# Two column tiles of the array for the two output halves of an expert's down projection

**Profile.** One profiled execution on the slowest core, in us unless ns is written; L12 is line 12 of the kernel. 1 busy time (PEld: TensorE's weight loads), 2 busy tenths in 40 slices (PEclk: granted clock), 3 DMA queues, 4 the chain that ended last, 5 costly groups with the idle time before them and its releaser, 6 DMA issues.

```text
span 1456.4 us, 19191 instructions
## 1 busy us (share of the span) xinstructions
PE 1385.2 (95%) x5606; PEld 881.2 (61%) x5606; DVE 1048.0 (72%) x1369; ACT 842.8 (58%) x1073; POOL 285.2 (20%) x290
## 2 busy tenths in 40 slices
PE   7999999999759999999999999999999999999990
PEld 5888888888645555555555555555555555555540
DVE  5755555554668788788788788788788787787854
ACT  5433322332266676676676676676677677676741
POOL 0000000000032232232232232222221121133211
PEclk9999999999879999999999999999999999999995
DMA  8532323333369999999999999999999999999944
GB/s 284 217 100 87 100 87 99 88 110 122 145 250 365 409 414 412 409 410 406 407 411 415 414 407 414 412 409 412 405 406 410 407 410 404 415 413 417 399 157 174
DMA packets 73809, 459.82 MB, mean 316 GB/s; under 512 B 11200, under 2 KB 11200, under 8 KB 57280
## 3 DMA queue, kind: packets, MB, share of 16 engines
q1 hardware_dynamic: 68512, 451.23, 78.6%
q0 software_dynamic: 5280, 8.40, 1.7%
HBM read 453.63 MB, written 10.81 MB: 319 GB/s over the span
## 4 chain that ended last, share of the span: by engine, by line
PE 92%; DVE 2%; issue 1%; ACT 1%; DMA 1%; POOL 1%; POOLq 0%; DVEq 0%; SPq 0%; ACTq 0%
PE bank L662 33%; PE y_ps L686 31%; PE bank L513 14%; PE y_ps L513 6%; PE bank L585 3%; PE bank L651 3%; PE bank L674 1%; PE bank L530 0%; PE bank L607 0%; DMA gu_raw<-in_xT 0%; DVE resid L1205 0%; DMA gu_raw<-y_rows 0%; POOL rst L497 0%; PE y_ps L596 0%; ACT w_hi L826 0%
## 5 line engine op out<-in xcount | busy, mean ns | idle before, releaser
L1128 DVE TENSOR_TENSOR w_lo_r<-gu_raw,w_hi 128x1024 fp32r<-128x1024 f32 x512 | 594.4, 1218 | 125.5 <-ACT w_hi L826 125.2
L826 ACT ACTIVATE w_hi<-gu_raw 128x1024 fp32r<-128x1024 f32 x512 | 505.6, 1047 | 134.5 <-PE bank L662 87.2
L686 PE MATMUL y_ps<-dn_raw,b_sp 128*64 128x512 f32 x1024 | 453.1, 595 | 0.7 <-ACT b_sp L837 0.7
L662 PE MATMUL bank<-w_hi,xs 128*128 128x512 f32 x1024 | 415.6, 406 | 3.5 <-DVE w_lo_r L1128 1.8
L662 PE MATMUL bank<-w_lo_r,xs 128*128 128x512 f32 x1024 | 401.7, 392 | 0.0
L686 PEld LDWEIGHTS y_ps<-dn_raw,b_sp 128*64 128x64 f32 x1024 | 135.0, 137 | 284.8 <-issue 284.0
L662 PEld LDWEIGHTS bank<-w_hi,xs 128*128 128x128 f32 x1024 | 192.6, 188 | 98.3 <-issue 52.6
L662 PEld LDWEIGHTS bank<-w_lo_r,xs 128*128 128x128 f32 x1024 | 193.1, 189 | 37.3
L436 POOL DMA_INDIRECT y_rows<-arena,sca_idx x64 | 74.0, 1156 | 567.5 <-issue 506.8
L843 ACT ACTIVATE arena<-y_ps 64x512 f32<-64x512 f32 x64 | 37.8, 590 | 164.8 <-PE y_ps L686 164.5
L513 PE MATMUL bank<-dn_raw_r,arena_r 128*128 128x512 f32 x320 | 125.5, 392 | 0.0
(11 more groups left out here) (174 smaller groups left out, 1355.7 us busy)
## 6 DMA issues: line engine op xcount, KB each, us to landing
gu_raw<-in_w_gate SPq DMA_DIRECT2D x64, 2048.0 KB, 20.5
gu_raw<-in_w_up SPq DMA_DIRECT2D x64, 2048.0 KB, 20.1
dn_raw<-in_w_down SPq DMA_DIRECT2D x128, 1024.0 KB, 15.1
arena<-in_w_in SPq DMA_DIRECT2D x56, 512.0 KB, 3.6
gu_raw<-y_rows SPq DMA_DIRECT2D x4, 1024.0 KB, 7.9
arena<-in_w_out SPq DMA_DIRECT2D x7, 512.0 KB, 3.3
gu_raw<-in_xT SPq DMA_DIRECT2D x4, 512.0 KB, 7.3
resid<-in_x SPq DMA_DIRECT2D x1, 2048.0 KB, 8.0
```

What stands on the lines that cost most here:

```text
L662: last = pe.matmul(bank[b], xs[:, s, u * UC + c, :], part[:, k % RING, c * FE:(c + 1) * FE], start=(u == 0 and c == 0 and part is w_hi), s ...
L686: last = pe.matmul(bank[4 + h][0:CAP, :], hidT[:, c, :], dn_raw[:, s, c * D + h * HALF:c * D + (h + 1) * HALF], start=(c == 0), stop=(c == ...
L826: act.activation(w_hi[:, k % RING, :], gu_raw[:, 2 * s + half, u * UC * FE:(u + 1) * UC * FE], ACT.Copy).then_inc(hi_done, 1)
L1128: dve.tensor_tensor(w_lo[:, k % RING, :], gu_raw[:, 2 * s + half, u * UC * FE:(u + 1) * UC * FE], w_hi[:, k % RING, :].bitcast(F32), ALU.s ...
```

**Starting point.**

| | before |
|---|---|
| median of 3 runs | 1459.25 us (1458.12 to 1459.26) |
| span of the profiled execution | 1456.4 us |
| TensorE matmuls, busy | 1385.2 us (95%) |
| VectorE, busy | 1048.0 us (72%) |
| ScalarE, busy | 842.8 us (58%) |
| down projection, 1024 matmul instructions | 453.1 us, 595 ns each |
| gate and up products, 2048 matmul instructions | 817.3 us, 406 and 392 ns each |
| TensorE's share of the chain that ended last | 92%; of it the down projection 31% of the span |
| DMA, 16 engines, mean over the span | 316 GB/s |

**Task.**

```python
def expert_block(args):
    xe, e = args                                  # xe: up to 128 token rows x 1024
    hid = jax.nn.silu(xe @ w_gate[e]) * (xe @ w_up[e])   # 1024 -> 512
    return hid @ w_down[e]                        # 512 -> 1024

yb = lax.map(expert_block, (xb, blk_e))
y_rows = yb.reshape(n_rows, -1) * row_w[:, None]
return jnp.zeros_like(h).at[row_tok].add(y_rows)
```

**Patch.** The matmuls of output half 1 write to partitions 64 to 127 of bank 5 instead of 0 to 63, which puts them, with their stationary operand, on columns 64 to 127 of the array. VectorE reads them from there. Order, number, operands and waits are those of before.

```diff
@@ def down(n, i, s)
                     for h in range(2):
-                        last = pe.matmul(bank[4 + h][0:CAP, :], hidT[:, c, :],
+                        last = pe.matmul(bank[4 + h][h * CAP:(h + 1) * CAP, :], hidT[:, c, :],
                                          dn_raw[:, s, c * D + h * HALF:c * D + (h + 1) * HALF],
                                          start=(c == 0), stop=(c == NF - 1))
@@ def y_half(n, i, s)
                 dve.wait_ge(down_done[1], n + 2)
                 dve.wait_ge(ye_free[s], i + 1)
-                dve.tensor_copy(ye[s][:, HALF:D], bank[5][0:CAP, :]).then_inc(ye_ready[1], 1)
+                dve.tensor_copy(ye[s][:, HALF:D], bank[5][CAP:2 * CAP, :]).then_inc(ye_ready[1], 1)
```

**Predicted.** TensorE stood first in the chain of waits, with the DMA engines as full. Steady stage 3 us, start 2 us and tail 8 us sum to 13 us: 1459 - 13 = 1446 us, 8 times in 10 between 1428 and 1460 us.

**After the run.** The edit saved 0.57% of the run time.

The changed kernel takes 1450.2 us (median of 4 runs, 1449.05 to 1451.17), against 1458.87 us (4 runs, 1458.12 to 1459.26) of the kernel before that ran beside it. The ratio is 0.9943, with a 95% interval of 0.9929 to 0.9957: 0.6% faster, 8.7 us. The spans of the two profiled executions, 1456.4 and 1449.5 us, lie 6.9 us apart; the profiled execution of after is about 1 us slower than its median.

What follows compares the result with a forecast made beforehand.

Steps and rivals of the forecast that it cites:

- The two tiles would run side by side: Each expert's down projection: 16 instructions in two column tiles overlap, about 3.6 us instead of 7.08 us.
- a second limit directly behind TensorE: Expert stage: DMA engines are as full as TensorE, share 1.01 at 410 GB/s, so TensorE's 223 us are not expected.
- The steady stage: Run of the 64 experts at full DMA: 0 to 0.4 us gained an expert, taken as 0.05 us, 3 us in all.
- the start: Start of the experts: DMA share falls to 0.85 for 16 us because buffers were still held, worth 2 us.
- The tail: After the loads end near 1397: TensorE's remaining 22 us, to 1419.5, fall to about 14, worth 8 us.
- The other side: Down projections: no overlap, and 8 tile changes an expert each bare a 0.14 us weight load; 1531 us, slower 0.08.

**Why the prediction was right, and where a term was off.**

**Forecast and outcome.** 1446 us was forecast, 13 us less than before, within 1428 to 1460 us; measured were 1450.2 us, 8.7 us less. The direction and the main mechanism held; the gain was forecast half again too large, and two terms of its sum did not reach the end.

**The two tiles would run side by side and take 3.6 us instead of 7.08 us: right.** The trace after shows 3.65 us for the same 16 instructions. With the loops exchanged, so that the instructions of a tile stand together in the queue, the same work in the same tiles took 5.42 us: the gain depends on neighbours in different tiles. TensorE's matmul time fell by 125.5 us (1385.2 to 1259.7 us), and the kernel by 8.7 us.

**The main cause of that small outcome: the DMA rate was a second limit directly behind TensorE.** The forecast read it from a full DMA share at 410 GB/s and from ScalarE's short waits for gate weights; this was right. After the change the gate loads were issued every 15.82 us, where TensorE had set 15.62 us an expert before. Per expert the kernel moves 6.42 MB (6.29 MB of weights and a 64th of the 8.40 MB that the row gathers and scatters move), which is 15.66 us at 410 GB/s; at 15.82 us it is 406 GB/s. Three runs show that the DMA is the limit. With a sixth of the weight bytes left out, the kernel before took 1458.26 us instead of 1457.82, and the changed kernel 1295.31 us instead of 1450.2. With three quarters of the down projection's multiplications left out, 165 us of TensorE's time, the changed kernel still took 1447.24 us. So the kernel before was held by TensorE and the changed one is held by the DMA, at nearly the same pace. The page "HBM Reference" of the Trainium skill, section Specifications (TRN2), puts a core streaming alone at about 425 GB/s, bounded by its 16 DMA engines; the stage here, with row gathers and scatters among the weight loads, averages 409 to 411 GB/s from 600 to 1200 us in every kernel that is held by it.

**The steady stage (3 us) and the start (2 us): almost nothing was left of them.** This is the step that failed. The forecast gave an expert 15.2 us of DMA time at 422 GB/s and 15.6 us at 410, and took 0.05 us an expert as gained. It had its bytes from the rate times TensorE's own 15.62 us, so at that rate the DMA could not come out slower than TensorE. It was slower: the changed kernel took 15.82 us an expert, and in the kernel before the gate weights already landed only every 15.77 us, while TensorE ran at 15.62 us from its store and the time from issue to landing grew from 16 to 24 us. The start did fill up: its DMA share went from 0.85 to 1.01 and its rate from 322 to 381 GB/s. The changed kernel was 11.0 us ahead in its requests after ten experts, because it could draw on the two experts in store, but its requests then waited 25 us for their landing. When the last gate weights land, 0.7 us of the forecast 5 us are left (1390.52 us before, 1389.81 after). Asking for a load earlier does not make it land earlier when the DMA already delivers as fast as it can.

**The tail (8 us): right in kind, a little too large.** The forecast had the loads over near 1397 us, from a mean DMA share of 0.55 over 16 us. In windows of 4 us the share falls to 0.21 (1392 to 1396 us) and rises to 0.93 (1400 to 1404 us): two loads of 1 MB of down weights, issued near 1397 us, came last, and the last gate weights had landed at 1390.52 us. From that landing to the end of the last matmul it is 29.4 us before and 23.2 us after, 6.2 us less. Two of the shortened down projections lie there with nothing beside them, 2 x 3.4 us. A part was given back in front of them: TensorE's last up product took from 1399.18 to 1404.61 us, 5.4 us, where it took 3.9 us before. TensorE had stood idle for 1.47 us ahead of it, the granted clock was 0.63 in the 4 us from 1400 on, and seven of its matmuls started 0.43 us after the last one instead of 0.23, 1.4 us in all. The slower product, 1.5 us, uses up nearly all of the 1.66 us by which it began earlier, so both kernels start the last but one down projection within 0.12 us of each other.

**The other side did not come.** No overlap, and with it a weight load of 0.14 us laid bare at each of 8 changes of tile, worth 72 us in all, would have made a down projection 8.2 us long. It took 3.65 us, so the loads cost nothing beside the other tile's matmuls.

**What to carry to other kernels.**

When two resources are both full, shortening one is worth only what lies outside the stage that they share, here the work behind the landing of the last gate weights: 6.2 of the 6.9 us by which the two traces differ. Look at how the time from issue to landing develops over the stage. Where it grows, as from 15.8 to 24.1 us here, the kernel is living on its store, and the hidden limit is already a little slower than the pace that the store allows. To see which of two full resources holds a kernel, take work from one of them alone and look whether the time follows.

**What the runs showed of the hardware.**

- Matmuls with different moving data in the two column halves of the array ran at the same time, in plain float32 with 128 contraction rows: 16 instructions in 3.65 us instead of 7.08 us, with the length of one unchanged (598 and 595 ns), 1.94 times faster.
- TensorE does not need strictly alternating tiles. With eight instructions of one tile and then eight of the other, the whole took 5.42 us, which fits a second tile that starts about four instructions ahead. The page "TensorE: Matmul & The Clock Gate" of the Trainium skill, Part 3, says that matmuls start and end strictly in program order. By that rule only one of the 16 instructions could share its time with another tile's, and the down projection would have taken about 6.6 us; the measurement decides, at least for column tiles.
- The granted clock of TensorE fell in kernels whose TensorE paused: 0.89 to 1.0 in windows of 15 or 16 us of the stage after the change, 0.86 on average with a quarter of the down projection left (TensorE busy 459 of 600 us). It read 1.00 in the stage of the kernel before, where TensorE never paused, and in the DMA-held kernel with a sixth of the weight bytes left out (busy 584 of 600 us). Products started 0.43 us apart where it read 0.50 (1.2 GHz) and 0.23 us apart where it read 1.00 (2.4 GHz).
- The DMA share read 1.01 at 409 to 411 GB/s in every trace but one, that of the kernel held by TensorE among them, and 0.91 at 343 GB/s in the kernel before with a sixth of the weight bytes left out. The share alone doesn't tell whether the DMA holds a kernel.
- A weight load did not land evenly. Of the sixteen landing signals of the last gate load after the change, the eighth came at 1375.7 us and the last at 1389.8 us, with the mean DMA share at 0.23 from 1388 to 1392 us.
